# A new order for the mixers of the second block: taps from the first glu pair on, gate chains between halves of weight pieces, memory products in native fp32

## The edit

- **Order of the weight pieces.** `m`, then `a` and `g` in turn, piece by piece, `z`, `s`, `mld`, `xk`, `xv`, `t`, `cvp`, `out2`. The banks 0 and 1 alternate through all of them (`fm_places`), so that a piece waits for the eviction of the piece two before, also where the key changes.
- **Native fp32 for the memory.** `xk` and `xv` are multiplied from RAW itself (`whole`), by the memory's columns MF in fp32, with one product instead of three. They take no halves. Their raw buffer is free only when TensorE is done with them. The memory's squares are taken in layer 0 alone, its scale is kept in RSM.
- **Taps and short convolution.** The first tap of each channel group (both convolutions) goes from VectorE to ScalarE. The short convolution goes pair by pair behind the evictions of `m`. The taps of the first pair of groups start after its glu.
- **Chains between halves.** v, q, k, the gates, the running sum, the row maxima, the one-column products and the values are put between pieces of `a`, `g`, `z` or between the two halves of a `z` piece (`middle`).
- **Buffers.** The arena is laid out anew, so that these live at the same time; block-diagonal weights are built ahead of the short convolution; the scores have banks 4 to 7.
- **Small loads** are issued without the wait for the residual.
- **The memory's load** is issued ahead of the load of the third `mld` piece, after the last values.

The instructions' kinds are otherwise the same. The core of the diff:

```diff
-        for n, nm in ((0, "m"), (2048, "a"), (3072, "g"), (1024, "z")):
-            out += u_fm(w, n, n + 1024, f"in2{l}{nm}")
+        out += u_fm(w, 0, 1024, f"in2{l}m")
+        for n in range(0, 1024, 256):
+            out += u_fm(w, 2048 + n, 2304 + n, f"in2{l}a") + u_fm(w, 3072 + n, 3328 + n, f"in2{l}g")
+        out += u_fm(w, 1024, 2048, f"in2{l}z") + u_fm(w, 4096, 5120, f"in2{l}s")
         out += u_fm(A["ml_w_down_2"][l], 0, 1024, f"mld{l}")
-        for n, nm in ((4096, "s"), (5120, "t")):
-            out += u_fm(w, n, n + 1024, f"in2{l}{nm}")
-        out += u_fm(A["xa_wk_2"][l], 0, 1024, f"xk{l}")
-        out += u_tm(A["xa_wv_2"][l], 0, 8, f"xv{l}")
-        out += u_fm(A["cv_w_pw_2"][l], 0, 1024, f"cvp{l}")
+        out += u_fm(A["xa_wk_2"][l], 0, 1024, f"xk{l}") + u_tm(A["xa_wv_2"][l], 0, 8, f"xv{l}")
+        out += u_fm(w, 5120, 6144, f"in2{l}t") + u_fm(A["cv_w_pw_2"][l], 0, 1024, f"cvp{l}")
...
+    whole = {i for l in range(2) for key in (f"xk{l}", f"xv{l}") for i in CH[key]}
+    halved = [i for i in range(len(plan)) if i not in whole]
+    nth = {i: n for n, i in enumerate(halved)}
...
-            s.wait_ge(*lo(before[i]))
+            s.wait_ge(*(used if before[i] in whole else lo)(before[i]))
...
+            i = halved[n]
             a.wait_ge(*raw[slot_of[i]](i))
-            if i >= NH:
-                a.wait_ge(*used(i - NH))
-            a.activation(HI[:, i % NH, 0:size(i)], raw_at(i), ACT.Copy).then_inc(*hi.up(i))
+            if n >= NH:
+                a.wait_ge(*used(halved[n - NH]))
+            a.activation(HI[:, n % NH, 0:size(i)], raw_at(i), ACT.Copy).then_inc(*hi.up(i))
...
-        a.wait_ge(*dve_res("x", 1, 1))
...
+    def fm_places(l):
+
+        order = [(f"in2{l}m", j) for j in range(4)]
+        order += [(f"in2{l}{nm}", j) for j in range(4) for nm in "ag"]
+        for key in (f"in2{l}z", f"in2{l}s", f"mld{l}", f"xk{l}", f"in2{l}t", f"cvp{l}"):
+            order += [(key, j) for j in range(4)]
+        return {at: (n % 2, order[n - 2] if n > 1 else None) for n, at in enumerate(order)}
...
+        def chunk(key, j, H, L, first=None, middle=None):
+
+            i, (b, prev) = CH[key][j], places[key, j]
+            t.wait_ge(*lo(i))
+            if prev:
+                t.wait_ge(*act_ev(*prev))
+            if first:
+                for q in range(4):
+                    t.wait_ge(*first(q))
+                    mm_fm(t, i, b, H, L, 0, (2 * q, 2 * q + 1))
+            else:
+                mm_fm(t, i, b, H, L, 0, range(8))
+            if middle:
+                middle()
+            mm_fm(t, i, b, H, L, 1, range(8)).then_inc(*used.up(i))
...
+        chunk(f"in2{l}a", 0, X1H, X1L)
+        chunk(f"in2{l}g", 0, X1H, X1L)
+        values_rows(0)
+        values_rows(1)
+        chunk(f"in2{l}a", 1, X1H, X1L)
+        for cp in range(2):
+            product(2, cp, XM, 3, dve_two("bd", 2, l))
+        chunk(f"in2{l}g", 1, X1H, X1L)
+        values_rows(2)
+        values_rows(3)
+        t.wait_ge(*act_two("qkv", 2, 1, l))
+        gates(2, range(4), True, False)
...
+        chunk(f"in2{l}z", 1, X1H, X1L, middle=gate_rows)
+        t.wait_ge(*dve_two("maxrow", l))
+        turn(t, [(PS[:, 2, 16 + 4 * k:20 + 4 * k], MR[:, 128 * k:128 * k + 128]) for k in range(2)]).then_inc(
+            *pe_two.up("maxcol", l))
+        highest((0, 1))
+        chunk(f"in2{l}z", 2, X1H, X1L, middle=lambda: highest((2, 3)))
...
+        for j, i in enumerate(CH[f"xk{l}"]):
+            b, prev = places[f"xk{l}", j]
+            t.wait_ge(*raw[slot_of[i]](i))
+            t.wait_ge(*act_ev(*prev))
+            w = raw_at(i).rearrange("p (c n) -> p c n", c=8)
+            for nb in range(2):
+                for c in range(8):
+                    if j + nb == 0 and c % 2 == 0:
+                        t.wait_ge(*act_fm(("mem", l), c // 2))
+                    z = t.matmul(PS[:, b, 256 * nb:256 * nb + 256], w[:, c, 128 * nb:128 * nb + 128], MF[:, c, :],
+                                 start=(c == 0), stop=(c == 7))
+            z.then_inc(*used.up(i))
+        turn_conv(0)
+        turn_conv(1)
...
+        def first_taps(j):
+            a.wait_ge(*dve_two("glu", j, l))
+            for c in (2 * j, 2 * j + 1):
+                z = a.activation(UC[:, c, :], UP[:, c, 0:256], ACT.Identity, bias=pcol(f"cv_dw_b{l}", c),
+                                 scale=pcol(f"cv_dw_w{l}", c))
+            z.then_inc(*act_two.up("tap", j, l))
...
+            a.wait_ge(*act_ev(f"in2{l}m", j))
+            for c in (2 * j, 2 * j + 1):
+                z = a.activation(XC[:, c, :], XM[:, c, 0:256], ACT.Identity, bias=pcol(f"ml_conv_b{l}", c),
+                                 scale=pcol(f"ml_conv_w{l}", c))
+            z.then_inc(*act_two.up("tap4", j, l))
...
+        taps = [(c + i, k) for c in (0, 2, 4, 6) for k in range(1, 31) for i in range(2)]
 
         def conv_taps(n):
             for c, k in taps[:n]:
-                if k == 0:
-                    z = v.tensor_scalar(UC[:, c, :], UP[:, c, 0:256], pcol(f"cv_dw_w{l}", c), pcol(f"cv_dw_b{l}", c),
-                                        ALU.mult, ALU.add)
-                else:
-                    v.wait_ge(*dve_two("tap", c, k - 1, l))
-                    z = v.scalar_tensor_tensor(UC[:, c, :], UP[:, c, k:k + 256], pcol(f"cv_dw_w{l}", 8 * k + c), UC[:, c, :],
-                                               ALU.mult, ALU.add)
-                z.then_inc(*dve_two.up("tap", c, k, l))
+                v.wait_ge(*(dve_two("tap", c, k - 1, l) if k > 1 else act_two("tap", c // 2, l)))
...
+        v.wait_ge(*small_in.all())
+        for j in (2, 0, 1):
+            build(j)
+        for j in range(4):
+            conv4(j)
             split_lo(v)
-        v.wait_ge(*pool_two("xmpad", l))
-        v.wait_ge(*act_ev(f"in2{l}m", 3))
-        for c in range(8):
-            z = v.tensor_scalar(XC[:, c, :], XM[:, c, 0:256], pcol(f"ml_conv_w{l}", c), pcol(f"ml_conv_b{l}", c), ALU.mult,
-                                ALU.add)
-            for k in range(1, 4):
-                z.then_inc(*dve_two.up())
-                v.wait_ge(*dve_two.last())
-                z = v.scalar_tensor_tensor(XC[:, c, :], XM[:, c, k:k + 256], pcol(f"ml_conv_w{l}", 8 * k + c), XC[:, c, :],
-                                           ALU.mult, ALU.add)
-            if c < 7:
-                z.then_inc(*dve_two.up())
-        z.then_inc(*dve_two.up("conv4", l))
-        for _ in range(4):
-            split_lo(v)
-        for j in range(4):
-            v.wait_ge(*act_ev(f"in2{l}g", j))
-            v.tensor_tensor(UP[:, 2 * j:2 * j + 2, 30:286], UP[:, 2 * j:2 * j + 2, 30:286], R8[:, 2 * j:2 * j + 2, :],
-                            ALU.mult).then_inc(*dve_two.up("glu", j, l))
-            if j > 0:
-                if j == 1:
-                    v.wait_ge(*dve_two("glu", 0, l))
-                conv_taps(6)
-            split_lo(v)
-        v.wait_ge(*dve_two("glu", 3, l))
-
-        def build(j):
-            v.tensor_tensor(view(bd[j], [128, 8], [4, 32], [1, 4]), view(WB[:, 3 * l + j, :], [4, 8], [0, 32], [1, 4]),
-                            view(CST[:, C_BD:C_BD + 32], [0, 8], [1, 32], [0, 4]), ALU.mult).then_inc(
-                *dve_two.up("bd", j, l))
-
-        v.wait_ge(*small_in.all())
-        build(0)
-        build(2)
-        conv_taps(25)
-        v.wait_ge(*pe_two("vt", 3, l))
-        build(1)
-        conv_taps(25)
-        v.wait_ge(*pe_two("gates", l))
-        v.tensor_tensor(halves(GA), PS[:, 0, 0:16].rearrange("p (t h) -> p t h", t=2), view(mbg[:, l, :], [0, 2], [1, 8]),
-                        ALU.add).then_inc(*dve_two.up())
+        split_lo(v)
+        glu(0)
+        split_lo(v)
+        conv_taps(9)
...
+        gate_ym(3)
+        conv_taps(52)
+        for n in (18, 14, 240):
+            conv_taps(n)
...
-                if i == CH[f"in2{l}z"][3] + 8:
-                    s.wait_ge(*dve_fm(("ht", l), "lo", 3))
+                if i == CH[f"mld{l}"][2]:
+                    s.wait_ge(*pe_two("values", 3, l))
```

More of the change, by code:

```diff
@@ new lines, in values_rows @@
+        def values_rows(q):
+            k, hf = q // 2, q % 2
+            if q == 0:
+                t.wait_ge(*dve_two("bd", 2, l))
+                t.wait_ge(*act_ev(f"in2{l}m", 3))
+            if q > 1:
+                t.wait_ge(*act_two("vt", q - 2, l))
+            for c in range(4):
+                z = t.matmul(PS[:, 4 + q % 2, 128 * c:128 * c + 128], XM[:, 4 * hf + c, 3 + 128 * k:131 + 128 * k],
+                             bd[2][:, 4 * hf + c, :], start=True, stop=True)
+            z.then_inc(*pe_two.up("vt", q, l))
@@ new lines, in product, with gates @@
+        def product(j, cp, src, off, earlier):
+            b = 2 + cp % 2
+            t.wait_ge(*earlier)
+            for ci in range(2):
+                c = 2 * cp + ci
+                z = t.matmul(PS[:, b, 256 * ci:256 * ci + 256], bd[j][:, c, :], src[:, c, off:off + 256], start=True,
+                             stop=True)
```

(69 more changed lines are left out.)

492 lines of the change are left out of this document (269 added, 223 removed).

## The program it belongs to

```python
h = rmsnorm(x, norm_mix[l])
p = h @ w_in[l] + b_in[l]              # m, z, a, g, s, t: 1024 columns each
y_m = mlstm_branch(p[m], p[z], ...)    # conv of 4, block-diagonal q, k, v, gates, chunkwise memory
u = causal_dwconv(p[a] * sigmoid(p[g]), dw_w, dw_b)        # 31 taps, per channel
y_c = silu(layernorm(u, ln_g, ln_b)) @ w_pw + b_pw
merged = sigmoid(p[s]) * y_m + sigmoid(p[t]) * y_c
x = x + merged @ w_out[l]
x = x + cross_attention(rmsnorm(x, norm_x[l]), rmsnorm(mem, norm_mem[l]), wq, wk, wv, wo)
x = x + conv_ffn(rmsnorm(x, norm_ffn[l]), ...)
```

## The kernel as it stood

| | us |
|---|---|
| median of three runs (lowest, highest) | 3127.0 (3123.68, 3127.87) |
| the profiled execution | 3128.87 |
| its span, first to last instruction | 3127.5 |
| TensorE busy | 2715.2 (87%) |
| VectorE busy | 2273.5 (73%) |
| ScalarE busy | 1520.3 (49%) |
| TensorE's granted clock, mean | 0.924 |

### Its profile

One profiled execution on the slowest core, in us unless ns is written; L12 is line 12 of the kernel. 1 busy time (PEld: TensorE's weight loads), 2 busy tenths in 40 slices (PEclk: granted clock), 3 DMA queues, 4 the chain that ended last, 5 costly groups with the idle time before them and its releaser, 6 DMA issues. The chain is left out here.

```text
span 3127.5 us, 37863 instructions
## 1 busy us (share of the span) xinstructions
PE 2715.2 (87%) x15706; PEld 2402.0 (77%) x15706; DVE 2273.5 (73%) x2596; ACT 1520.3 (49%) x1531; POOL 31.4 (1%) x64
## 2 busy tenths in 40 slices
PE   3887897969999999999997587888898778888997
PEld 2777886757888888888885586887898777887897
DVE  4877666658888888888886568945577567854676
ACT  1423334427777777777774233434354433444453
POOL 0000000000000000000000000000000000000000
PEclk9978998969999999999998787989999878999999
DMA  7647764239999999999996231534355322443443
GB/s 245 216 155 276 282 224 128 99 121 362 347 349 363 347 354 357 347 360 347 349 362 229 58 108 60 170 109 161 108 180 184 121 68 86 145 144 125 147 169 109
DMA packets 368913, 662.15 MB, mean 212 GB/s; under 512 B 27707, under 2 KB 192095, under 8 KB 364511
## 3 DMA queue, kind: packets, MB, share of 16 engines
...
...
## 5 line engine op out<-in xcount | busy, mean ns | idle before, releaser
L381 DVE TENSOR_TENSOR LO<-RAW,HI 128x2048 fp32r<-128x2048 f32 (+2 forms) x429 | 971.7, 2270 | 440.9 <-ACT HI L373 440.7
L373 ACT ACTIVATE HI<-RAW 128x2048 fp32r<-128x2048 f32 (+2 forms) x429 | 811.7, 1897 | 439.9 <-PE PS L388 393.5
L386 PE MATMUL PS<-X1H,HI 128*128 128x256 f32 (+1 forms) x2256 | 651.7, 289 | 49.1 <-ACT AR L2069 26.0
L387 PE MATMUL PS<-X1L,HI 128*128 128x256 f32 (+1 forms) x2256 | 647.0, 287 | 0.0
L388 PE MATMUL PS<-X1H,LO 128*128 128x256 f32 (+1 forms) x2256 | 646.2, 286 | 0.0
L386 PEld LDWEIGHTS PS<-X1H,HI 128*128 128x128 f32 (+1 forms) x2256 | 440.1, 195 | 53.9 <-issue 39.8
L386 PE MATMUL PS<-HI,X1H 128*128 128x512 f32 x1120 | 456.9, 408 | 3.9 <-DVE LO L381 2.7
L387 PEld LDWEIGHTS PS<-X1L,HI 128*128 128x128 f32 (+1 forms) x2256 | 439.8, 195 | 2.1
L388 PEld LDWEIGHTS PS<-X1H,LO 128*128 128x128 f32 (+1 forms) x2256 | 439.0, 195 | 0.9
L388 PE MATMUL PS<-HI,X1L 128*128 128x512 f32 x1120 | 438.9, 392 | 0.0
L387 PE MATMUL PS<-LO,X1H 128*128 128x512 f32 x1120 | 438.5, 391 | 0.0
...
## 6 DMA issues: line engine op xcount, KB each, us to landing
RAW<-in_w_in_dram SPq DMA_DIRECT2D x68, 1024.0 KB, 5.2
RAW<-in_expert_w_gate_dram SPq DMA_DIRECT2D x66, 1024.0 KB, 5.2
RAW<-in_expert_w_up_dram SPq DMA_DIRECT2D x64, 1024.0 KB, 5.3
RAW<-in_expert_w_down_dram SPq DMA_DIRECT2D x62, 1024.0 KB, 5.6
RAW<-in_ffn_w_up_dram SPq DMA_DIRECT2D x55, 1024.0 KB, 5.5
AR<-in_expert_w_down_dram SPq DMA_DIRECT2D x50, 1024.0 KB, 5.6
AR<-in_expert_w_up_dram SPq DMA_DIRECT2D x48, 1024.0 KB, 5.8
AR<-in_expert_w_gate_dram SPq DMA_DIRECT2D x46, 1024.0 KB, 5.2
```

What stands on the lines that cost most here:

```text
L373: a.activation(HI[:, i % NH, 0:size(i)], raw_at(i), ACT.Copy).then_inc(*hi.up(i))
L381: v.tensor_tensor(LO[:, i % NH, 0:n], raw_at(i), HI[:, i % NH, 0:n].bitcast(F32), ALU.subtract).then_inc(*lo.up(i))
L386: t.matmul(o, lh, rh, start=first, stop=False)
L387: t.matmul(o, lh, rl, start=False, stop=False)
```

## Expected

The prediction took the order of work, not an engine's sum, as the bound, with TensorE's work behind it. Savings of 39.2 (layer 1), 38.7 (layer 0) and 7.8 us (small loads), together 85.7, gave 3041 us, range 3018 to 3083.

## Timing with the edit

The edit saved 3.1% of the run time.

The changed kernel takes **3029.57 us** (median of 4 runs, 3027.18 to 3030.74) against 3125.34 us (4 runs, 3122.07 to 3127.87): a ratio of 0.9693, interval 0.9676 to 0.971. The forecast was 3041 us, the range 3018 to 3083. The profiled execution took 3029.71 us, with a span of 3028.4.

What follows compares the result with a forecast made beforehand.

Steps and rivals of the forecast that it cites:

- Idle: TensorE's waits in the layer 1 mixer: 28.1 us left instead of 68.6.
- the `k` bank: Third pair of `k` products waits for its bank: about 1.7 us comes back.
- `ht`: Transposes of `ht` wait for VectorE's evictions and halves around `mld0`: 9.2 us.
- the last taps: TensorE waits after `xv`, since `t0` loads only after `xv0` and 44 taps follow its lower half: 7.5 us.
- `ut`: Transposes of `ut` after `t1` wait for eviction, `cvp0`'s upper half, table load and Silus: 5.3 us.
- Native fp32: Memory products `xk` and `xv` in fp32 add 12.3 us of TensorE work a layer; VectorE loses 22 us.
- Clock: Less TensorE work at half clock in a mixer, 13 us extra instead of 24: -11 us.
- Small loads: Start of layer 0: eight loads issued under the residual, so the squares start earlier: -7.8 us.
- fp32 at half clock: Rival: clock falls under `xk` and `xv`, +49 us per layer, 3139 us; chance 0.03.
- More waits: Rival: late entries from `a1` to `z3` hold all behind them, 19 us a layer, 3079 us; chance 0.22.
- The reordering wins little: Rival: last taps set the end as before; only small loads, borders and softplus are won, 3103 us; chance 0.03.
- Fewer waits: Rival: clock holds through the gates and the `t0` wait is shorter, 5 us each per layer, 3021 us; chance 0.12.

Runs made afterwards that it cites:

- e6: The changed kernel with running sum, gate rows, maxima and values together ahead of the first `z` piece instead of between pieces: 3049.9 us.
- e7: The changed kernel with the 55 early taps between the glu pairs moved behind the last gate of `y_m`: 3049.1 us.
- e2: e3 with the memory products back to three products with halves, the lower halves between groups of taps: 3050.4 us.
- e13: e8 with the gate products' block cut in two, memory products in halves, and taps moved forward into VectorE's gaps: 2954.8 us.
- e3: The changed kernel with all remaining taps on VectorE put before the lower halves of `t0`, `t1` and `t2`: 3007.1 us.
- e8: The changed kernel with e3's tap order and the transposes of `ht` and `ut` on four banks instead of two: 2967.7 us.
- e9: The changed kernel with the 16 first taps of a layer back on VectorE instead of ScalarE: 3032.0 us, ratio 0.9703.
- e1: The changed kernel with ScalarE again waiting for the first block's residual before it issues the small loads: 3037.0 us.

## Looking back

### Why the prediction was right

**Idle, 28.1 us forecast, 29.5 measured.** Term by term in layer 1: the `k` bank 1.7 and 1.55; `ht` 9.2 and 10.1; the last taps 7.5 and 8.06; `ut` 5.3 and 5.38; the norm 4.4 and 4.44. The chain for the last taps was put together from single durations (5.0, 1.9, 2.2, 5.5, 2.2, 11.9) and came out as 5.08, 1.92, 2.29, 5.54, 2.20, 11.89. What the old order cost is thus shown by what went, and e6 and e7 show that single places of the new one carry some 10 us a layer each. The bank alternation, the short convolution in pairs and the block-diagonal weights ahead of it were not undone one by one; that they removed the 10.18 and 8.50 us rests on the rows that are gone.

**Native fp32, +12.3 us forecast, +10.3 measured.** 27.8 + 27.65 against 23.3 + 21.8. The row I took (0.448 us) was a little dear for 0.433. By FP8 and Floating Point Precision, TensorE Precision Notes, of the Trainium skill, four passes against three would have given +15.0; here the ratio is 55.45 to the 45.1 that I took from the earlier trace rows, or 1.23, not 1.33. In exchange VectorE's sum fell from 274.85 to 247.86 us, as forecast (247). What I did not see is that the exchange is no gain by itself: it bought VectorE room in front of the last taps (e2: 20 us a mixer without it), and with taps laid into VectorE's gaps the halves are the better form (e13). Both readings are of later orders: e2 stands on e3. What native fp32 was worth in the changed kernel itself, where the load of `t0` sets the last tap, was not measured. The 9.3 us for the memory's columns went mostly with the order of the pieces and their new place in X2: with halves back, e2 waits 2.42 us there.

**Clock, -11 us forecast, about -16.6 by difference** (333.1 + 10.3 - 326.8; -15.7 in layer 0). This is the term that was mis-sized, and most of the 11 us by which the forecast was high: some 5 us in each of two mixers. It can also be read from the stretches in which the granted clock is 0.50. All of them summed, TensorE alone (lengths, then busy time), for the mixer of layer 1 before and after, with the longest one of before ahead:

```profile
2552.69:2583.41 30.72, 23.50 (x93) 0.50 0.00 1
...
sum 98.48, PE 60.38; mean PE 6.71
...
sum 45.73, PE 30.43; mean PE 4.35
```

If work costs double there, half of the busy time is extra: an estimate of 30.2 us before, where I had 24, and of 15.2 after, where I had 13. The difference is -15.0; the last 1.6 us stay open. Both numbers were too small, and part of their errors cancelled in the -11, which is luck. The long stretch above, from the gates on, and the 3.4 us of values behind it give 13.5 of the 30.2 where I had 11.5; transposes and restarts behind waits give 13.8 where I had 10 for five. In the new order gates, scores and values hold 6.8, as forecast, and the transposes and restarts 8.4 instead of 6. The estimate agrees with e8, whose busy time at 0.50 is 13.8 us less than after's (16.6) and whose whole busy time is 6.9 less.

**First taps**, costed at nothing: nothing (e9). **Small loads, -7.8 us**: 7.8 in the trace, 7.4 in e1.

**The rivals.** *fp32 at half clock* needed 0.78 us per 256 columns and clock 0.50 under `xk`; it was 0.433 at 1.00. *More waits* needed 12 waits of 0.93 us from `a2` to `z3`; the one wait there is the 1.55. *The reordering wins little* would have left the last taps at the old distance. *Fewer waits* wanted a shorter wait for `t0` and a clock that holds through the gates. Its 3021 us lie nearer to the measured time (8.6 us) than my 3041 do (11.4), but neither came: the wait was 8.06, and the clock fell:

```profile
2477.00:2481.00 4.00, 4.00 (x21) 0.50 0.00 0
```

(by stretch, TensorE alone: us, busy, clock, DMA, GB/s). TensorE is busy all of this time, in the block of 8-column products, as in the earlier trace rows. TensorE: Matmul & The Clock Gate (Part 1) of the Trainium skill lets the clock hang on how busy the engine is. In this row the profile counts the engine as busy all the time, and the clock stands at 0.50. The block stands behind the wait of 1.55 us, and no run of the new order has one without the other. In the kernel before, a block of 96 records fell from 1.00 to 0.50 behind a wait of 0.7 us, which speaks for the block as the cause and does not show it.
